# A two-layer hybrid attention trunk: another order of B's and C's operand steps, of the opening, of the final normalization and of the weight copies

## The edit

B's attention steps begin three product groups later and end where they did. C's first four head halves (two heads, queries and keys) get a stretch of their own, C operands, ahead of the scores, which begin in C1's last unit. A weight unit's copy (`split`), which stood first among the steps behind a group, now stands behind those up to the first score step there. In the opening, ScalarE runs a square root ahead of its first copies, its normalization of tile 3 and its copies of the memory values come later, the zeros of E's keys are written at the start, and the transposes of the last tile move by some groups. The offset of tile 2 passes from GpSimd to VectorE, in the first LayerNorm by a step `bias` and in the two others by the form that tile 3 had; `l1` and `l2` get other places in O1.

```diff
+def diff_operands():
+    parts = [("C", j, m, part) for j in range(2) for m in range(2) for part in range(2)]
+    return [[("qt", "C", 0)], [("ev",) + parts[0]]] + [[("er",) + a, ("ev",) + b] for a, b in zip(parts, parts[1:])] + [[("er",) + parts[-1]]]
 def diff_steps():
-    out = [[("qt", "C", 0)]] + [[] for _ in range(5)]
-    early = {}
-    for j in range(NH):
+    out, early = [], {}
+    for j in range(2, NH):
         for n in range(4):
-            m, part = divmod(n, 2)
-            at = n - 5 if j == 0 else 2 * (4 * j - 4) + 1 + n
-            early.setdefault(at, []).append(("ev", "C", j, m, part))
-            early.setdefault(at + 1, []).insert(0, ("er", "C", j, m, part))
-    for n in range(5):
-        out[1 + n] += early.get(n - 5, [])
+            at = 2 * (4 * j - 4) + 1 + n
+            early.setdefault(at, []).append(("ev", "C", j) + divmod(n, 2))
+            early.setdefault(at + 1, []).insert(0, ("er", "C", j) + divmod(n, 2))
     for i in range(UNITS + 3):
...
     ("A rotations", ("B0", 0, 0), ("B0", 2, 3), 0.0),
-    ("B attention", ("gE0", 0, 1), ("gE1", 3, 3), 0.0),
+    ("B attention", ("gE0", 0, 4), ("gE1", 3, 3), 0.0),
     ("top of tile 3", ("gE0", 2, 0), ("gE1", 3, 4), 0.0),
...
     ("lambda", ("gB0", 2, 0), ("gB0", 2, 0), 0.0),
-    ("C attention", ("C1", 0, 2), ("D0", 3, 1), 0.0),
+    ("C operands", ("C1", 0, 3), ("C1", 2, 3), 0.0),
+    ("C attention", ("C1", 3, 0), ("D0", 3, 1), 0.0),
     ("D norms", ("D0", 3, 1), ("D1", 0, 2), 0.0),
...
     for old, new in zip(WEIGHTS, WEIGHTS[3:]):
-        extra[at[old + (parts(old[0]) - 1,)]].append(("split",) + new)
+        split_at[at[old + (parts(old[0]) - 1,)]] = [("split",) + new]
     splits = [("split",) + w for w in WEIGHTS[:3]]
-    start = [("ln0", 0), ("ln0", 1), ("mkv", 0), ("ln0", 2), ("xj", 0, 0), ("xj", 0, 1), splits[0], splits[1], ("ln0", 3), ("mkv", 1),
-             ("xj", 1, 0), ("xj", 1, 1), splits[2], ("ln0", 4)]
+    start = [("ln0", 0), ("ln0", 1), ("ez",), ("mkv", 0), ("ln0", 2), ("xj", 0, 0), ("xj", 0, 1), splits[0], splits[1], ("ln0", 3),
+             ("mkv", 1), ("xj", 1, 0), ("xj", 1, 1), ("mv",), splits[2], ("ln0", 4)]
     extra[at[(ORDER[0], 1, 1)]] += [("xj", 2, 0), ("xj", 2, 1)]
-    extra[at[(ORDER[0], 0, 2)]] += [("xj", 3, 0), ("xj", 3, 1)]
+    extra[at[(ORDER[0], 2, 1)]] += [("xj", 3, 0), ("xj", 3, 1)]
     extra[at[(ORDER[0], 2, 2)]].append(("ek",))
...
-    for t in range(NT - 1):
-        i, j = {0: (("O1", 2, 1), ("O1", 3, 1))}.get(t, (("O1", 1, t + 1), ("O1", 2, t + 1)))
-        extra[at[i]].append(("l1", t))
-        extra[at[j]].append(("l2", t))
-    extra[at[("O1", 3, 3)]] += [("l1", 3), ("l2", 3)]
+    extra[at[("O1", 2, 1)]].append(("l1", 0))
+    extra[at[("O1", 3, 1)]] += [("l2", 0), ("l1", 1)]
+    extra[at[("O1", 2, 2)]].append(("l2", 1))
+    for t in (2, 3):
+        extra[at[("O1", 3, t)]] += [("l1", t), ("l2", t)]
     steps = list(start)
-    for g, more in zip(groups, extra):
+    for i, (g, more) in enumerate(zip(groups, extra)):
         steps.append(("grp",) + g)
-        steps += more
+        n = next((n for n, s in enumerate(more) if s[0] == "S"), len(more))
+        steps += more[:n] + split_at.get(i, []) + more[n:]
     return steps
...
             for t in range(NT - 1):
-                sp.wait_ge(normed.sem, normed.at(DEPTH - 1, ("t", t)))
+                if t < BIASED:
+                    sp.wait_ge(normed.sem, normed.at(DEPTH - 1, ("t", t)))
+                else:
+                    sp.wait_ge(gained.sem, gained.at(DEPTH - 1, ("done", t, 1)))
                 sp.dma_start(out[0, t * P:(t + 1) * P, :], X[:, t, :]).then_inc(stored.sem, stored.step(("first", t), 16))
...
                 half = slice(j * 512, (j + 1) * 512)
-                sp.wait_ge(gained.sem, gained.at(DEPTH - 1, ("last", j)))
+                sp.wait_ge(gained.sem, gained.at(DEPTH - 1, ("done", NT - 1, j)))
                 sp.dma_start(out[0, (NT - 1) * P:NT * P, half], X[:, NT - 1, half]).then_inc(stored.sem, stored.step(("first", NT - 1 + j), 16))
...
                 for step in PLAN:
-                    if step[0] == "ln0" and L == 0 and 0 < step[1] < NT:
+                    if step[0] == "ln0" and L == 0 and 0 < step[1] <= BIASED:
                         offset(0, step[1] - 1, ("first", step[1] - 1), LN_IN[:, D:2 * D], gained0, normed0)
-                    if step[0] == "l2" and step[1] < NT - 1:
+                    if step[0] == "l2" and step[1] < BIASED:
                         offset(L, step[1], ("t", step[1]), LN_IN[:, D:2 * D])
...
             act.wait_ge(ident_in.sem, ident_in.at(0, ("first", "i")))
+            nc.scalar.activation(LAM[:, 7:8], CN[:, C_EPS:C_EPS + 1], ACT.Sqrt)
             for j in range(4):
...
                                              bias=CN[:, C_EPS:C_EPS + 1]).then_inc(rooted0.sem, rooted0.step(("first", t)))
-                        normalize(0, t, ("first", t), summed0, scaled0)
+                        if t < NT - 1:
+                            normalize(0, t, ("first", t), summed0, scaled0)
+                    elif step == ("ln0", NT) and L == 0:
+                        normalize(0, NT - 1, ("first", NT - 1), summed0, scaled0)
                     elif kind == "l1":
-                        if step[1] < NT - 1:
+                        if step[1] < BIASED:
                             normalize(L, step[1], ("t", step[1]))
-                    elif step == ("mkv", 1):
+                    elif kind == "mv":
                         act.wait_ge(m_done.sem, m_done.at(L, ("mkv", 1)))
...
+            def bias(t):
+                dve.wait_ge(gained0.sem, gained0.at(0, ("first", t)))
+                nc.vector.tensor_tensor(X[:, t, :], X[:, t, :], LN_IN[:, D:2 * D],
+                                        ALU.add).then_inc(gained0.sem, note(gained0, ("first", "biased", t)))
             dve.wait_ge(ident_in.sem, ident_in.at(0, ("first", "i")))
...
                             scale(0, t, ("first", t), ("first", t), rooted0, summed0)
+                            if t > BIASED:
+                                bias(t - 1)
                         elif L == 0:
                             gain(0, NT - 1, ("first", NT - 1), LN_IN[:, 0:D], scaled0, gained0)
-                            dve.wait_ge(gained0.sem, gained0.at(0, ("first", NT - 1)))
-                            nc.vector.tensor_tensor(X[:, NT - 1, :], X[:, NT - 1, :], LN_IN[:, D:2 * D],
-                                                    ALU.add).then_inc(gained0.sem, note(gained0, ("first", "last")))
+                            bias(NT - 1)
                             dve.wait_ge(first_in.sem, first_in.at(0, ("first", "c")))
...
                         t = step[1]
-                        if t < NT - 1:
+                        if t < BIASED:
                             gain(L, t, ("t", t), LN_IN[:, 0:D])
...
                                                                in1=LN_IN[:, D + j * 512:D + (j + 1) * 512], op0=ALU.mult,
-                                                               op1=ALU.add).then_inc(gained.sem, note(gained, ("last", j)))
+                                                               op1=ALU.add).then_inc(gained.sem, note(gained, ("done", t, j)))
                     elif kind == "mj":
...
                                                 TL[:, 0:3, n].bitcast(F32), ALU.subtract).then_inc(rest.sem, note(rest, step))
+                    elif kind == "ez":
+                        for j in range(NH):
+                            go(nc.vector.memset(TL[rows(j)[1], j, MEM:2 * MEM].bitcast(F32), 0.0))
                     elif kind == "ek":
-                        for j in range(NH):
-                            r, o = rows(j)
-                            go(nc.vector.memset(TL[o, j, MEM:2 * MEM].bitcast(F32), 0.0))
                         for j in range(NH):
...
```

More of the change, by code:

```diff
@@ L260, in plan @@
     extra = [[] for _ in groups]
+    split_at = {}
     def spread(steps, first, last, bend=0.0):
@@ L293, in plan @@
         "E attention": att_steps("E"), "A attention": att_steps("A"), "B attention": att_steps("B"),
-        "C attention": diff_steps(), "D attention": att_steps("D"),
+        "C operands": diff_operands(), "C attention": diff_steps(), "D attention": att_steps("D"),
         "A rotations": tiles("rot"), "D norms": tiles("rms"), "D latents": tiles("cj"),
@@ L334 @@
 PIECE = 320
+BIASED = 2
 assert len(LOADS) % NRAW == 0
@@ L909, in _ @@
                         claim(name)
-                        if L == 0 and t == NT - 1:
-                            pe.wait_ge(gained0.sem, gained0.at(0, ("first", "last")))
+                        if L == 0 and t >= BIASED:
+                            pe.wait_ge(gained0.sem, gained0.at(0, ("first", "biased", t)))
                         elif L == 0:
                             pe.wait_ge(normed0.sem, normed0.at(0, ("first", t)))
-                        elif t == NT - 1:
```

(3 more changed lines are left out.)

## The program it belongs to

```python
h = layer_norm(x, ln0_g, ln0_b)
for l in range(DEPTH):
    h = hybrid_layer(h, mem, ...)

def hybrid_layer(x, mem, ...):           # x (1, 512, 1024)
    pr = split_projection(x @ w_in)
    o_a = dsa_attention(aq, ak, av, iq, ik, pr['i_w'])      # top-128 keys per query
    o_b = moba_attention(bq, bk, heads(pr['b_v'], N_HEADS, HEAD_DIM))
    o_c = rms_norm(diff_attention(cq, ck, cv, lam), diff_norm) * (1.0 - lam_init)
    o_d = mla_attention(qn, qr, kn, kr, dv)
    o_e = memory_attention(heads(pr['e_q'], N_HEADS, HEAD_DIM), mkv[:, :, 0], mkv[:, :, 1])
    y = o * jax.nn.silu(pr['z'].reshape(b, t, N_BRANCH, BRANCH_W))
    u = jnp.einsum('btnc,ncd->btnd', y, w_branch)
    g = jax.nn.sigmoid(pr['g'].reshape(b, t, N_BRANCH, d))
    out = jnp.sum(g * u, axis=2) @ w_out
    return layer_norm(DN_ALPHA * x + out, ln_g, ln_b)
```

## The kernel as it stood

| what | value |
|---|---|
| median of 3 runs | 1364.76 us (1363.45 to 1365.77) |
| the profiled execution, its own time | 1364.27 us |
| its span in the trace | 1362.6 us |
| TensorE matmul busy | 1316.3 us (97%) |
| VectorE / ScalarE / GpSimd busy | 713.8 / 666.3 / 672.7 us |
| chain that ended last | TensorE 81%, VectorE 10%, ScalarE 5% |

### One profiled run, no edit

The page is one execution under the profiler, slowest core; times in us unless marked ns, Lnnn a source line. Parts: engine busy times, 40 slices in busy tenths (PEclk is TensorE's granted clock), DMA queues, the critical chain, the costliest instruction groups (busy, mean ns, idle before and its releaser), DMA issues.

```text
span 1362.6 us, 18905 instructions
## 1 busy us (share of the span) xinstructions
PE 1316.3 (97%) x6744; PEld 1113.2 (82%) x6744; DVE 713.8 (52%) x1697; ACT 666.3 (49%) x1328; POOL 672.7 (49%) x850
## 2 busy tenths in 40 slices
PE   7999989999999999999999999899999999999996
PEld 6888878888878998888887888788888789888885
DVE  4656776554347464512355568565433664444134
ACT  4465335365467475533244643454645764654232
POOL 4443443354555454467445435234445553645764
PEclk9999999999999999999999999899999999999999
DMA  7322222221331143242313223222223212423321
GB/s 283 101 85 63 84 79 78 58 84 63 92 91 55 46 124 102 59 123 65 133 56 102 69 68 103 78 59 72 82 62 108 63 51 73 113 59 89 95 87 62
DMA packets 147053, 116.47 MB, mean 85 GB/s; under 512 B 5520, under 2 KB 131856, under 8 KB 146704
## 3 DMA queue, kind: packets, MB, share of 16 engines
q1 hardware_dynamic: 146816, 114.22, 28.2%
q10 hardware_dynamic: 144, 1.05, 0.2%
HBM read 112.10 MB, written 3.15 MB: 85 GB/s over the span
## 4 chain that ended last, share of the span: by engine, by line
PE 81%; DVE 10%; ACT 5%; issue 2%; DMA 1%; SPq 0%; POOL 0%; DVEq 0%; ACTq 0%
PE product L801 19%; PE product L803 19%; PE product L802 19%; PE scores L1026 3%; PE context L1073 3%; PE transposed L1039 3%; PE branch_product L801 3%; PE branch_product L803 3%; PE branch_product L802 3%; PE context L1056 2%; DVE index_scores L1548 1%; DMA residual<-in_x_dram 1%; DVE top_eight L1554 1%; ACT weights_head L1097 1%; DVE vector_scratch L1331 1%
## 5 line engine op out<-in xcount | busy, mean ns | idle before, releaser
L785 POOL TENSOR_TENSOR weights_rest<-raw_weights,weights_head 128x320 fp32r<-128x320 f32 (+3 forms) x672 | 546.0, 844 | 384.9 <-ACT weights_head L1097 384.9
L801 PE MATMUL product<-weights_head,stationary_head 128*128 128x512 f32 (+3 forms) x768 | 291.0, 379 | 5.0 <-DVE stationary_rest L1425 2.3
L1097 ACT ACTIVATE weights_head<-raw_weights 128x1280 fp32r<-128x1280 f32 (+4 forms) x178 | 198.0, 1115 | 189.8 <-PE product L803 148.6
L803 PE MATMUL product<-weights_head,stationary_rest 128*128 128x512 f32 (+3 forms) x768 | 284.7, 371 | 0.0
L802 PE MATMUL product<-weights_rest,stationary_head 128*128 128x512 f32 (+3 forms) x768 | 284.4, 370 | 0.0
L801 PE MATMUL product<-stationary_head,weights_head 128*128 128x512 f32 x640 | 262.7, 410 | 0.0
L802 PE MATMUL product<-stationary_rest,weights_head 128*128 128x512 f32 x640 | 252.8, 395 | 0.0
L803 PE MATMUL product<-stationary_head,weights_rest 128*128 128x512 f32 x640 | 252.5, 395 | 0.0
L770 POOL TENSOR_TENSOR merged<-merged,activated 128x256 f32<-128x256 f32 x128 | 93.2, 750 | 257.1 <-DVE activated L1692 256.9
L801 PEld LDWEIGHTS product<-weights_head,stationary_head 128*128 128x128 f32 x768 | 144.7, 188 | 28.1 <-POOL weights_rest L785 4.6
L1227 ACT ACTIVATE probabilities<-probabilities,negated_maxima 128x256 f32<-128x256 f32 (+3 forms) x160 | 86.5, 540 | 165.8 <-DVE negated_maxima L1571 164.2
(11 more groups left out here) (232 smaller groups left out, 1893.8 us busy)
## 6 DMA issues: line engine op xcount, KB each, us to landing
raw_weights<-in_w_in_dram SPq DMA_DIRECT2D x104, 512.0 KB, 3.7
raw_weights<-in_w_in_dram SPq DMA_DIRECT2D x72, 256.0 KB, 2.9
raw_weights<-in_w_branch_dram SPq DMA_DIRECT2D x80, 128.0 KB, 3.7
raw_weights<-in_w_out_dram SPq DMA_DIRECT2D x16, 512.0 KB, 3.6
merged<-in_w_mem_kv_dram SPq DMA_DIRECT2D x8, 512.0 KB, 7.3
raw_weights<-in_w_in_dram SPq DMA_DIRECT2D x8, 416.0 KB, 3.1
raw_weights<-in_w_in_dram SPq DMA_DIRECT2D x8, 296.0 KB, 4.5
residual<-in_x_dram SPq DMA_DIRECT2D x4, 512.0 KB, 11.1
```

What stands on the lines that cost most here:

```text
L785: ins = nc.gpsimd.tensor_tensor(WL[:, sw, part], RAW[:, sr, part], WH[:, sw, part].bitcast(F32), ALU.subtract)
L801: nc.tensor.matmul(dst, sh, mh, start=start, stop=False)
L803: return nc.tensor.matmul(dst, sl, mh, start=False, stop=stop)
L1097: return nc.scalar.activation(dst, src, ACT.Copy, scale=scale)
```

## Forecast, written ahead of the run

TensorE, busy for 97% of the span, was taken to bound the kernel. The terms summed to 20 us, less 1 us for new small waits: 19 us won, so 1346 us, with a range of 1338 to 1356.

## On the chip

New time over old: 0.9834, so faster.

The change takes 1341.42 us (median of 4 runs, 1339.93 to 1343.1) where the kernel before takes 1364.11 us in the same comparison: a ratio of 0.9834, with a 95% interval of 0.9816 to 0.9851, about 22.7 us less. The profiled execution's span fell from 1362.6 to 1341.5 us, and TensorE's busy time from 1316.3 to 1307.1 us, although it does the same 6744 matmuls.

What follows compares the result with a forecast made beforehand.

Steps and rivals of the forecast that it cites:

- B's begin: Transposes of B's queries wait 4.7 us per layer for VectorE; three product groups fill the gap, winning 8.5 of 9.5 us.
- C's begin: Scores wait 2.1 us per layer for VectorE; operand copies in a stretch ahead of them win 3.5 of 4.5 us.
- The clock: Four stretches holding these waits, at granted clock 0.97 or 0.98, cost 9 us; half comes back, 4.5 us.
- The weight copies: Moved weight copies, put together with the opening at 1 us won, a guess.
- The way to the other side: Later weight copies make rests late; TensorE waits some 0.6 us at a good forty units, 25 us, about 1371 us.
- The opening: Changes in the kernel's opening, put together with the weight copies at 1 us won, a guess.
- The tail: Tile 2's scaling and gain, in VectorE's short form, finish while TensorE still works on tile 3: 2.5 us won.
- The 1 us for new small waits in B's denser stretch: In B's denser stretch, new small waits were expected to cost 1 us, taken off the sum of 20 us.

## Review

### Why the time fell by more than its forecast, and by which parts

The forecast was 19 us less, and 22.7 us were measured; direction and range held, and several terms of the sum were of another size.

The main cause is that TensorE no longer loses time in two ways at the begins of B and C, by waiting and then by running at half clock. With B's later begin alone the kernel took 1351.2 instead of 1364.42 us, with C's earlier operands alone 1358.61 us: 13.2 and 5.8 of the 22.7 us.

- **B's begin, forecast as 8.5 us of idle time.** The waits fell from 9.5 to 1.4 us, as three product groups now fill most of the gap. That is 8.1 us, and the size held.
- **C's begin, forecast as 3.5 of 4.5 us of idle time.** The mechanism held, as the copies of the second head's operands no longer stand between a gate and a score; but small waits of up to 0.7 us come up among the scores, with this part alone only 1.6 us of waiting went, and with the whole change 2.1. For the rest of the 5.8 us that this part is worth there is the clock, which was 1.00 at C's begins with this part alone; its share was not taken apart by a run.
- **The clock, forecast as 4.5 us for all four begins.** This term was too small. The four stretches showed mean clocks that came to 9 us of TensorE's time, and half was taken, on the supposition that the other half was the idle time itself. With matmuls that nobody reads in the place of B's wait, and the wait kept, the kernel was 4.8 us faster (ratio 0.9963, 0.995 to 0.9975) and the clock stayed at 1.00: so B's two begins alone cost this much in clock. C's two begins add about 3.4 us by their stretches in the trace before (390 to 394 us at 0.52 and 0.62, and 1058 to 1064 us at 0.78, 0.50 and 0.87), an estimate from one execution. Some 8 us, nearly all of the 9, were paid while TensorE worked, at times at the lower of its two levels, 1.2 instead of 2.4 GHz. The Trainium skill, "TensorE: Matmul & The Clock Gate", Part 1, says that the throttled clock is the default state and that activity releases it; the filled wait agrees, with 1.00 instead of 0.57 in the four microseconds behind it.
- **The weight copies, forecast with the opening as 1 us.** Alone they gave 3.3 us (interval 1.4 to 4.6). 2.8 us of waits for contexts of the A and D attention go: each had stood behind a transposed probability that ScalarE copied after a weight unit. Some of this came up again in small steps, and the trace shows 1.9 us that belong to the copies. The way to the other side that the forecast named, late weight rests at forty units, did not come: with the copies moved alone TensorE waited 0.5 us for rests, against 2.2 us before.
- **The opening, the other half of that 1 us, was the step with the wrong sign.** The early square root takes a table load of 1.28 us out from between the memory's transposes and their copies. (The Trainium skill, "ScalarE: Activation LUTs", What ACT_TABLE_LOAD costs, puts a load at 1283 ns; the trace agrees with 1.28 us.) The products on the memory then begin earlier, at 10.18 instead of 11.03 us, and overtake the loading of their weights: with this root alone the kernel was slower, 1366.07 against 1362.83 us (1.0022, 1.0011 to 1.0033). In the trace of the whole change TensorE waits 3.8 us for the second piece, until 17.70 us, and goes on at a clock of 0.57 and 0.58 in the stretches of 16 to 20 and 20 to 24 us; without the root that wait is gone and the last product starts 2.8 us earlier. Together the copies and the root gave almost nothing, 3.3 us less and 3.2 us more, so that the guess of 1 us came near by two misses that cancel. Why the piece itself lands later is open. It landed at 17.66 and 18.21 us in the two traces with the early root, and at 15.0 to 16.0 us in the six without it. The copy of the transposed memory back to DRAM, 1 MB, starts 0.85 us earlier (9.96 against 10.81 us) and may take its bandwidth, but no run moved it alone.
- **The tail, forecast as 2.5 us, gave 1.2.** The step that failed is that VectorE's own form would be done while TensorE still works on the last tile. It began on the third tile at 1330.73 us, when TensorE's last product began, and ran until 1334.45. VectorE is the engine that the last tile waits for: from the residual of the third tile to that of the fourth it took 5.22 us with ScalarE's scaling in between and 5.33 us without. The 1.2 us come later, in two halves. GpSimd no longer adds an offset beside the last tile, and from the fourth tile's residual to the last store's issue 0.6 us less pass: VectorE's pass over 1024 columns there took 1.28 us instead of 1.64. The last store then lands 2.0 us after its issue instead of 2.8. Before, the third tile's store of 512 KB was issued at 1358.09 us, just ahead of the last two at 1358.65 and 1359.31; now it has landed, at 1337.88, before they are issued. No run takes the two halves apart.
- **The 1 us for new small waits in B's denser stretch did not come:** TensorE has no wait there but the 0.7 us at each begin.

That the sum came as near as it did is in part luck, as its misses have both signs: the clock gave some 8 us for 4.5, but the tail 1.2 for 2.5 and C's waits 2.1 for 3.5.

The parts that ran alone sum to 19.1 us less (13.2, 5.8 and 3.3 us less, 3.2 us more). Of the 3.6 us that this leaves to the whole, the tail holds 1.2 by the trace; the rest, 2.4 us, is no larger than the intervals of the parts, and the other steps that the opening moved were not run alone.

### What to carry to other kernels

A gap in TensorE's work can cost its length and then a stretch at half clock: here a wait of 4.7 us cost some 2 us more behind it, one of 2.1 us some 1.7 us more in the trace before, and waits of 0.7 us nothing that the clock shows. The price is not the same in every execution: the same wait of 2.1 us left the clock at 1.00 in one trace. So read the granted clock in the few microseconds behind each gap before sizing what it is worth, and take the time from several executions. Starting a consumer earlier wins nothing where its next input is the limit, and it lost 3.2 us here, where the new wait fell into the middle of TensorE's work. Moving work from another engine to the one that the last step waits for does not shorten the tail by what the other engine took: here the way to the last tile grew by 0.1 us.

### What the runs showed of the hardware that was not expected

- Unused matmuls in a wait paid for themselves: 20 of them, 4.70 us, in each layer, made the kernel 4.8 us faster without shortening the chain that they waited on.
- A wait as short as 2.09 us at C's begin was followed by a granted clock of 0.52 and 0.62 in the next 4 us, but not in every execution. With only the early square root added, the same wait of 2.09 us ended at 391.10 us in the first layer, and the clock stayed at 1.00; behind its second one it fell to 0.50. A wait of 1.75 us in the opening of the kernel before left it at 1.00 too. The first layer's stretches, of the kernel before and then with the early root alone:

```profile
390.00:392.00 2.00, 2.00 (x6) 1.61 (x7) 1.94 (x5) 1.94 (x7) 2.00 (x3) 0.52 0.00 0
392.00:394.00 2.00, 2.00 (x7) 1.59 (x6) 1.85 (x3) 1.88 (x5) 1.92 (x3) 0.62 0.00 0
```

```profile
390.00:392.00 2.00, 0.90 (x4) 0.81 (x5) 1.80 (x6) 1.98 (x5) 1.78 (x3) 1.00 0.00 0
392.00:394.00 2.00, 2.00 (x11) 1.65 (x10) 1.93 (x5) 1.94 (x6) 2.00 (x3) 1.00 0.00 0
```

- VectorE's pass over 128x1024 elements with two tensor inputs took 1.28 us alone (the fourth tile of the changed kernel). Beside GpSimd's additions it took 1.47 us (the changed kernel's third tile) and 1.64 us (the fourth tile of the kernel before).
